# Attention on TensorE: the turning of probabilities ahead of the scores of the next heads

### What does this kernel compute?

```python
# prompt: 1024 new frames, chunks of 64; each reads its own chunk and the previous 8
sc = einsum('blhd,bmhd->bhlm', qc, kb) * scale + bias      # 8 heads x 64
p  = softmax(where(valid, sc, -inf))
o  = einsum('bhlm,bmhd->blhd', p, vb)
# sample: 8 running streams of 16 frames, each with 512 cached keys and values
sc = einsum('blhd,bmhd->bhlm', q, k_all) * scale + bias
o  = einsum('bhlm,bmhd->blhd', softmax(sc), v_all)
```

### Which lines change?

In each step of TensorE's loop the turning of unit `st - 3` is issued before the scores of unit `st`, where it was issued after them. Values and side jobs stay where they were, and the loops of the other engines are as they were.

```diff
             for st in range(STEPS):
+                if 0 <= st - 3 < NU:
+                    turn(st - 3)
                 if st < NU:
                     if not prompt(st):
                         scores_stream(st)
                     elif st % STEP % 2 == 0:
                         scores_pair(st)
-                if 0 <= st - 3 < NU:
-                    turn(st - 3)
                 u = st - 5
```

### What does the profiler show before the change?

How to read it: one execution, slowest core, us unless ns; L and a number is a source line. 1 busy time by engine, 2 the same in 40 slices (tenths; PEclk the granted TensorE clock), 3 DMA queues, 4 the chain that set the end, 5 groups by cost and what they waited for, 6 DMA issues and landing times. The chain is left out here.

```text
span 2044.1 us, 34231 instructions
## 1 busy us (share of the span) xinstructions
PE 1954.5 (96%) x14050; PEld 1767.8 (86%) x14050; DVE 747.8 (37%) x1478; ACT 634.3 (31%) x1238; POOL 590.0 (29%) x456
## 2 busy tenths in 40 slices
PE   7999999999998888899799999999999999999998
PEld 7899999999984566687699879999999999999996
DVE  5211777111125654555554182222222222222225
ACT  5101222100015664344353245222222222222222
POOL 3111111112221002543254244333333333333333
PEclk9999999999997998999799999999999999999999
DMA  4322223522226313031153332111111111111123
GB/s 118 102 93 87 76 87 128 197 88 97 89 93 215 104 63 84 27 113 39 33 170 119 104 124 83 42 44 50 43 42 42 42 42 42 42 42 42 46 76 147
DMA packets 159273, 169.22 MB, mean 83 GB/s; under 512 B 14187, under 2 KB 130043, under 8 KB 159150
## 3 DMA queue, kind: packets, MB, share of 16 engines
q1 hardware_dynamic: 152814, 141.52, 22.5%
q10 hardware_dynamic: 6336, 25.96, 3.2%
HBM read 126.84 MB, written 40.55 MB: 82 GB/s over the span
## 5 line engine op out<-in xcount | busy, mean ns | idle before, releaser
L2330 DVE TENSOR_TENSOR t_acc<-t_acc,t_B 128x512 f32<-128x512 f32 x252 | 173.4, 688 | 540.7 <-PE t_B L2423 540.7
L116 PE MATMUL i_ps<-x_hi,i_w_lo 128*128 128x384 f32 x1008 | 337.4, 335 | 0.0
L116 PE MATMUL i_ps<-x_hi,i_w_hi 128*128 128x384 f32 x1008 | 337.4, 335 | 0.0
L116 PE MATMUL i_ps<-x_lo,i_w_hi 128*128 128x384 f32 x1008 | 337.3, 335 | 0.0
L2410 PE MATMUL t_B<-t_merged_hi,t_wm_lo 128*128 128x384 f32 x768 | 256.9, 335 | 1.0 <-POOL t_wm_lo L2035 1.0
L2410 PE MATMUL t_B<-t_merged_lo,t_wm_hi 128*128 128x384 f32 x768 | 256.6, 334 | 0.0
L2410 PE MATMUL t_B<-t_merged_hi,t_wm_hi 128*128 128x384 f32 x768 | 256.6, 334 | 0.0
L106 POOL TENSOR_TENSOR i_w_lo<-i_w_raw,i_w_hi 128x1024 fp32r<-128x1024 f32 x44 | 105.3, 2394 | 433.6 <-ACT i_w_hi L101 433.6
L2035 POOL TENSOR_TENSOR t_wm_lo<-t_raw,t_wm_hi 128x1024 fp32r<-128x1024 f32 x49 | 119.0, 2428 | 295.6 <-ACT t_wm_hi L2110 295.6
L116 PEld LDWEIGHTS i_ps<-x_hi,i_w_lo 128*128 128x128 f32 x1008 | 189.8, 188 | 0.0
L116 PEld LDWEIGHTS i_ps<-x_lo,i_w_hi 128*128 128x128 f32 x1008 | 189.7, 188 | 0.0
(11 more groups left out here) (338 smaller groups left out, 3475.8 us busy)
## 6 DMA issues: line engine op xcount, KB each, us to landing
proj<-i_out ACTq DMA_DIRECT2D x44, 576.0 KB, 2.8
i_w_raw<-in_w_in SPq DMA_DIRECT2D x44, 512.0 KB, 3.9
t_raw<-in_w_up SPq DMA_DIRECT2D x32, 512.0 KB, 4.2
t_raw<-in_w_down SPq DMA_DIRECT2D x32, 512.0 KB, 3.6
t_gates<-proj SPq DMA_DIRECT2D x48, 192.0 KB, 2.6
a_k_cache<-in_cache_attn_k SPq DMA_DIRECT2D x8, 1024.0 KB, 5.2
a_v_cache<-in_cache_attn_v SPq DMA_DIRECT2D x8, 1024.0 KB, 5.3
d_c<-proj SPq DMA_DIRECT2D x3, 1536.0 KB, 8.4
```

Of the source, the lines that this page charges most:

```text
L116: last = pe.matmul(out, a[s][:, c, :], b[:, c, tokens], start=k == 0, stop=k == n - 1)
L2330: dve.tensor_tensor(a, a, B[(ND * j + d) % 4][:, :], ALU.add).then_inc(added, 1)
```

### What were the times without the change?

| | |
|---|---|
| median of three runs | 2040.19 us |
| the profiled execution | 2045.85 us, span 2044.1 us |
| attention loop and its lead-in, from 613 to 797 us of the span | 184 us |
| busy there: TensorE, ScalarE, VectorE | 155.51, 113.83, 104.83 us |
| granted TensorE clock from 640 us to 797 us | 0.99 to 1.00 |
| whole span: TensorE, VectorE, ScalarE busy | 96%, 37%, 31% |

### What was expected?

TensorE was taken to set the attention stage's pace, though not full; gains and losses per step summed to about plus 0.5 us per full block, perhaps 0.8 per short one, 4 to 5 us in all: 2044 us, range 2036 to 2053.

### Did it help?

Change in run time: +0.71%.

The changed kernel takes 2055.6 us (median of 13 runs, 2046.8 to 2059.2) against 2040.19 us before (median of 13 runs). The ratio is 1.0071, 95% interval [1.0061, 1.0081], so slower by 0.6 to 0.8%, some 14.5 us (0.0071 x 2040). The forecast was 2044 us with a range to 2053.

A forecast was written before the change was run, and what follows sets the result against it.

The forecast's parts named there:

- The change in the queue: Attention stage, TensorE's queue: only the order changes, no instruction added or removed; the 0.80 us idle in a pair step goes.
- The new ring of scores, read, exponential, copy, turning, scores: Attention, scores to next scores: 1.38 us to VectorE's read, 0.9, 0.9 to 1.0, 0.76, 0.7; 4.7 us in all.
- these two step kinds: Attention steps with a cache turning (5.36 us before) and without one (about 4.8): gains of 0.7 and 0.1 us.
- The sum: Attention stage total: about plus 0.5 us per full block, perhaps plus 0.8 per short one, four of each; 4 to 5 us later.
- The stream step: Attention step where the stream head's values wait for VectorE's output copy, 1.22 us idle before: plus 0.7 to 0.8 us.
- The step after it: Attention interval from head 6 to the stream, with ScalarE's cache copies between scores and next scores: plus 0.6 us.
- the last one: Attention interval from the stream to head 0, the block's last step: stays even, 0 us.
- The other side: Attention copies come early enough, roughly 30 idle stretches of 0.8 us saved whole: 2018 us; faster by over 0.5% given 0.05.

### Why was the prediction wrong?

The main cause of the loss is the single PSUM buffer that the values are written to. TensorE may start the next values only when VectorE has copied the last result out, and VectorE has that copy queued behind two 0.82 us reads of the newest scores. In the old order TensorE did scores, turning, 0.79 us of idle time, turning and then values, so the copy was done when the values came up. In the new order one turning has moved ahead of the scores and the idle time is gone; the values come up 0.7 us after the scores' end and wait 1.26 us. From the scores of heads 0 and 1 to the scores of heads 2 and 3 the time is now set by a loop through that buffer: 1.38 us to VectorE's first read, 1.49 for the two reads, 0.44 for the copy and the start of the values, 1.24 for the values and 0.69 for the turning, 5.24 us in all (745.20 to 750.44 in the changed kernel's trace), where the old order took 4.78. With the output copy put ahead of the reads and nothing else changed, the changed kernel went from 2055.6 us to 2026.72 us, and the wait on that copy vanished from the values.

**The change in the queue: right.** No work was added. The idle time at the second turning, 0.80 us per pair, did go from the steps with the scores of heads 0 and 2 (scores and values are made for two heads at once; a block has heads 0 to 7 and then one stream unit); TensorE's wait for ScalarE's copy fell from 10.5 to 3.4 us over the stage.

**The new ring of scores, read, exponential, copy, turning, scores: right in kind, a little too long, and not what set the pace.** It was put at 4.7 us and measures 4.51 us where it can be seen alone, in the new order with the output copy early: 1.38 to the read, 0.87 for it, 0.83 from the exponential to the copy (0.9 to 1.0 was forecast), 0.73 to the next turning and 0.70 for that. In the changed kernel the time from scores to scores is 5.24 us for heads 0 to 2 (4.78 before) and, with cache work, 5.69 us for heads 2 to 4 (5.36 before).

**"So these two step kinds gain 0.7 and 0.1 us": this step failed.** The two kinds are heads 2 to 4 (with cache work) and heads 0 to 2. They lose 0.33 and 0.46 us, a miss of 1.6 us in each full block. The sum looked for the longest ring through ScalarE and put the pair values' wait for the output copy at nothing, without a reason. That wait stood in the code of the pair values, and the forecast named the same wait for the stream values without carrying it over. The rest of the step holds: with the output copy early in both orders, the new order gains 0.86 and 0.26 us in the same two places. With the new order at heads 0 and 2 alone the kernel took 2045.3 us and a full block 25.48 us instead of 24.54, where the forecast's reasoning gave 24.4 or less.

**The stream step, plus 0.7 to 0.8 us: right.** It measures 0.75 us (6.43 to 7.18), and for the reason given (with the output copy early in both orders only 0.07 us is left of it): a turning that used to lie inside the wait for the output copy now stands before the scores, and the idle time of the stream values grows from 1.22 to 1.91 us.

**The step after it (heads 6 to the stream), plus 0.6, and the last one, even: right in sign.** They measure plus 0.40 and plus 0.01 us. The 0.40 is no effect of the output copy: that interval is 5.22 us in the changed kernel with the early copy too, and 4.82 us in the old order with it. As forecast, the wait is for ScalarE's copy of a turned block, which stands behind its copy of cached keys (they start at 767.07 and 766.53). 0.32 us of it shows as idle time ahead of the turning that now precedes the stream scores:

```profile
767.83 0.77 PE L990 MATMUL a_TR<-ident,a_s 128*128 128x128 f32 x5 [0.32 <-ACT a_p_t L812]
```

**The sum.** It was plus 0.5 us in a full block and 4 to 5 us in all. It measures plus 1.95 us in a full block, 12.7 us over the stage in the profiled pair, and 14.5 us by the ratio. Of the 1.95 us, the three intervals whose values wait for the output copy hold 1.54 (0.46 + 0.33 + 0.75). For the shorter blocks it was plus 0.8 us; from stream scores to stream scores three of them measure plus 1.19, 0.97 and 1.46, of which the first holds a longer stretch at the lower clock (granted 0.62 from 640 us to 645 us, against 0.95 before).

A few us of the 14.5 appear to go with the clock. The mean granted clock of a run has a median of 0.981 in the changed kernel's 13 runs, and of 0.9855 in the 14 runs of the kernel before that were timed with the experiments. At 0.983 two runs of each took 2052.51 and 2054.92 us against 2043.63 and 2044.3, about 10 us more; at 0.981 five runs took 2055.6 to 2059.2 us against a single 2044.07. How much of the loss is the clock's is not settled beyond that, and single executions of the changed kernel spread by 12 us.

**The other side.** It was said that the time would be 2018 us if the ring never closed and each of roughly 30 idle stretches of 0.8 us were saved whole. The count was too high: the kernel before has 14 such stretches at a turning, 10.5 us in all, which would give about 2030 us; and 30 of 0.8 us would be 24 us, or 2016. Even with the output copy out of the way the time is 2026.72 us, and 0.53 us of a pair's idle time comes back as a wait in the ring. The early copy alone takes the old order to 2033.65 us, and the new order on top of it saves another 6.9 us. So the order was not at fault by itself: it is slower by 14.5 us with the late copy and faster by 6.9 us with the early one.

What the trace shows agrees with a sentence of the Trainium skill, Perfetto Trace Analysis, section Optimization Strategy: a gap that keeps coming back on the engine that should be full can mean that SBUF or PSUM is short for the next tile. Here the gap before the values is 1.26 us, twice in each full block, though the early copy closed it without another buffer. A second buffer for the values was not tried, as the attention's tiles take up all eight PSUM banks. The Trainium skill, PSUM — Partial Sum Buffer, section "PSUM bank collisions raise a hardware error", asks for PSUM to be guarded by bank and quadrant and not by address; a second half of the same bank would therefore not do, and no run here shows it.

### What carries over to other kernels?

When an order is changed on the engine that sets the pace, go through every wait of every instruction whose place moves relative to the others, and ask when its releaser runs in its own engine's queue. Idle time at one instruction can hide the wait of the next one: it is won only if that next wait is already over. A small copy that frees a single buffer (0.28 us here) belongs at the front of its engine's step, ahead of long work that itself waits for the engine it frees; moving it gave 7.7 us to the old order (2041.39 to 2033.65) and 28.9 us to the new one (2055.6 to 2026.72, the first from the earlier timing).

### What did the runs show that was not expected?

Two edits that look independent do not add up. The early output copy brings 0.49% to the old order, the new order alone costs 0.71%, and both together gain 0.77% over the kernel before, because the new order takes away the time in which the late copy used to finish.

The releaser that a row names was wrong for a wait on several semaphores: the stream values' idle time was put down to ScalarE's copy (1.22 us, L812) or to "issue" (1.91 us), and in both orders all of these waits but one of 0.4 us vanished when only VectorE's output copy was moved.

TensorE's clock also fell in another place. In the changed kernel the granted clock was 0.71 from 785 us to 790 us, a part at 1.2 GHz and a part at 2.4, still inside the attention; in the same stretch the kernel before had 1.00, all at 2.4 GHz. In the 5 us ahead of it TensorE was busy for 3.73 us in the changed kernel and for 4.86 in the kernel before. A thin stretch alone does not account for it: from 755 us to 760 us the changed kernel's TensorE was busy for only 3.09 us, and the granted clock stayed at 1.00 there and in the next 5 us. With the new order at heads 4 and 6 and the stream alone two such stretches lie inside the attention, 0.77 from 725 us to 730 us and 0.66 from 775 us to 780 us. What brings them on is open. The view by windows of the changed kernel, TensorE alone (stretch, its length, busy time and instructions, granted clock, DMA share, GB/s):

```profile
780.00:785.00 5.00, 3.73 (x37) 1.00 0.00 0
785.00:790.00 5.00, 4.13 (x53) 0.71 0.01 3
```

A turning of five blocks starting at 788.00 us took 1.27 us and not 0.77. Both kernels have such a stretch again at the start of the next stage (0.61 from 800 us to 810 us before, 0.50 from 810 us to 820 us after), and the last block, with the stretch at 785 us in it, took 27.66 us (768.53 to 796.19) and not 26.49. That is 1.2 us of the stage's 12.7, so it does not carry the result.
